# Softmax stage of a hybrid decoder layer: the first group first, the halo in slots of its own within the fourth group, diagonal key blocks alternating with full ones

## The edit

The halo no longer stands ahead of the first group. Its scores come in two halves (key blocks of the one bank and of the other), each in a slot of its own in the rotation, at the 9th and 13th step after the end of group 3; its values come in two parts of two heads each, again in slots, at the 18th and 22nd step, from where ScalarE copies them to raw; its denominator and norm stand at the 26th and 33rd step. Its exponentials lie in the second buffer of the running sum PaccP, which group 5 uses next. The groups begin at once: block 0 waits for the last values of V, block 1 for the last normalised q, block 2 for the last turn of q and k, whose TensorE product is now issued between blocks 1 and 2. Within a group the diagonal blocks now alternate with the last full ones: with kd the first diagonal block, the order is 0 to kd-6, then kd, kd-5, kd+1, kd-4, kd+2, kd-3, kd+3, kd-2, kd-1. The first group, with 8 blocks, takes 0, 4, 1, 5, 2, 6, 7, 3. The number and sizes of the groups' instructions stay the same.

```diff
@@ -389,11 +389,11 @@
     Wo = sb(rs_, "Wo", [128, 8 * 1024], BF16, side="right")
     NPT = 5
     osum = sb(ph, "osum", [128, 512], F32)
-    hPT = osum[:, :].bitcast(BF16)
     PT = bufs(ph, "PT", NPT, [128, 1024], BF16)
     raw = sb(ph, "raw", [128, 1024], F32)
     PaccP = bufs(ph, "PaP", 2, [128, 1024], BF16)
     PaccO = bufs(ph, "PaO", 2, [128, 1024], BF16)
+    hPT = PaccP[1]
     rec = sb(ph, "rec", [128, 1024], F32)
     rms = sb(ph, "rms", [128, 512], F32)
...
@@ -810,52 +810,76 @@
 
     groups = [None] + [(hp, 512 * gq, 4 + 8 * gq) for hp in range(4) for gq in range(4)]
     NG = len(groups)
-    pairs = [(g, kb) for g in range(1, NG) for kb in range(groups[g][2] + 4)]
+
+    def key_order(kd):
+
+
+        if kd == 4:
+            return [0, 4, 1, 5, 2, 6, 7, 3]
+        n = kd - 5
+        return list(range(n)) + [kd, n, kd + 1, n + 1, kd + 2, n + 2, kd + 3, n + 3, n + 4]
+
+    pairs = [(g, kb) for g in range(1, NG) for kb in key_order(groups[g][2])]
     NP = len(pairs)
     g_last = {g: n for n, (g, kb) in enumerate(pairs)}
-    g_last[0] = -1
+    g_first = {g: min(n for n, (g1, kb) in enumerate(pairs) if g1 == g) for g in range(1, NG)}
+    first_old = {g: min(n for n, (g1, kb) in enumerate(pairs) if g1 == g and kb < 4) for g in range(1, NG)}
+    first_new = {g: min(n for n, (g1, kb) in enumerate(pairs) if g1 == g and kb >= 4) for g in range(1, NG)}
+    AFTER = 3
+    CLOSED = [g for g in range(1, AFTER + 1)] + [0] + list(range(AFTER + 1, NG))
+
+    def closed_before(g):
+
+        n = CLOSED.index(g)
+        return CLOSED[n - 1] if n > 0 else None
+
     last_of_head = {hp: max(p for p, (g, kb) in enumerate(pairs) if groups[g][0] == hp) for hp in range(4)}
-    first_of_7 = min(p for p, (g, kb) in enumerate(pairs) if kb >= 28 or groups[g][1] >= 1536)
-    den_step = {g_last[g] + 3: g for g in range(NG)}
-    ms_step = {g_last[g] + 11: g for g in range(NG)}
+    e = g_last[AFTER]
+    hS_step = {e + 9: 0, e + 13: 1}
+    hm_step = {t + 3: j for t, j in hS_step.items()}
+    hO_step = {e + 18: 0, e + 22: 1}
+    den_step = {g_last[g] + 3 if g else e + 26: g for g in range(NG)}
+    ms_step = {g_last[g] + 11 if g else e + 33: g for g in range(NG)}
 
     def pair_off(p):
         g, kb = pairs[p]
         return max(0, (kb - groups[g][2]) * 128)
 
-    def at_walk(halo_score, score, halo_value, value, den, ms):
-
-        halo_score()
+    def at_walk(halo_score, score, halo_value, value, den, ms, turn):
+
         score(0)
         score(1)
+        turn()
         score(2)
         for t in range(NP + 11):
             if t + 3 < NP:
                 score(t + 3)
-            if t == 1:
-                halo_value()
+            if t in hS_step:
+                halo_score(hS_step[t])
             if 1 <= t <= NP:
                 value(t - 1)
+            if t in hO_step:
+                halo_value(hO_step[t])
             if t in den_step:
                 den(den_step[t])
             if t in ms_step:
                 ms(ms_step[t])
 
...
-    uses = [e for e in ev if e[0] not in ("O", "hO")]
+    uses = [e for e in ev if e[0] != "O"]
...
     def dve_at_walk(halo_mask, acc, raw, o, mix):
-        halo_mask()
-        raw(0)
         for t in range(NP + 13):
             if t < NP:
                 acc(t)
-            if t + 2 in den_step and t > 0:
+            if t in hm_step:
+                halo_mask(hm_step[t])
+            if den_step.get(t + 2, 0) > 0:
                 raw(den_step[t + 2])
             if t - 3 in den_step:
...
@@ -1380,18 +1409,23 @@
             dn_bank_free(5)
         P.matmul(df_rot[0][:, a0:512], lhsT=rotT, rhs=turn_in[g % 2][:, a0:512], start=True, stop=True).then_inc(df_pe.sem, 1)
 
-    def pe_halo_score():
-
-        ps = slot(("hS",))
+    def h_keys(j):
+
+        return [kb for kb in range(HKB) if h_at(kb) // 512 == j]
+
+    def pe_halo_score(j):
+
+        ps = slot(("hS", j))
+        keys = h_keys(j)
+        P.wait_ge(at_act.sem, slot_free(("hS", j)))
         for sm, v in turned(df_last[6] // 4):
             P.wait_ge(sm, v)
-        P.wait_ge(df_dve.sem, df_dve.at["qn", NDF - 1])
-        for kb in range(HKB):
+        for kb in keys:
             w = h_cols(kb)
             for hp in range(4):
                 c = h_at(kb) + hp * w
                 q = by_map(qTh[:, hp * 2 * NHT:(hp + 1) * 2 * NHT])[:, :, 2 * h_seg(kb):NHT]
-                ins = P.matmul(by_map(ps[:, c:c + w]), lhsT=kTd[:, hp * 4096 + kb * 128:hp * 4096 + (kb + 1) * 128], rhs=q, start=(c % 512 == 0), stop=(hp == 3 and kb in (19, HKB - 1)))
+                ins = P.matmul(by_map(ps[:, c:c + w]), lhsT=kTd[:, hp * 4096 + kb * 128:hp * 4096 + (kb + 1) * 128], rhs=q, start=(kb == keys[0] and hp == 0), stop=(kb == keys[-1] and hp == 3))
         ins.then_inc(at_pe.sem, 1)
 
...
@@ -1399,28 +1433,34 @@
         hp, q0, kd = groups[g]
         off = pair_off(p)
         ps = slot(("S", p))
-        if use_n["S", p] >= 3:
-            P.wait_ge(at_act.sem, slot_free(("S", p)))
-        elif p == 0:
+        if p == 0:
+            P.wait_ge(df_act.sem, df_act.at["v", NB - 1])
+        elif p == 1:
+            P.wait_ge(df_dve.sem, df_dve.at["qn", NDF - 1])
+        elif p == 2:
             P.wait_ge(df_dve.sem, df_dve.at["u1", NGR - 1])
         else:
-            P.wait_ge(df_act.sem, df_act.at["v", NB - 1])
-        if p == first_of_7:
-            for sm, v in turned(NGR - 1):
+            P.wait_ge(at_act.sem, slot_free(("S", p)))
+        if hp == 0 and p == g_first[g]:
+            for sm, v in turned(df_last[2 * (q0 // 512) + 1] // 4):
                 P.wait_ge(sm, v)
         for m in range(2):
             lo, hi = 64 * m, 64 * m + 64
             ins = P.matmul(ps[:, m * 512 + off:(m + 1) * 512], lhsT=kTd[lo:hi, hp * 4096 + kb * 128:hp * 4096 + (kb + 1) * 128], rhs=qTd[lo:hi, hp * 2048 + q0 + off:hp * 2048 + q0 + 512], start=True, stop=True)
         ins.then_inc(at_pe.sem, 1)
 
-    def pe_halo_value():
-        P.wait_ge(at_dve.sem, at_dve.at[("hm",)])
-        for hp in range(4):
+    def pe_halo_value(j):
+
+        ps = slot(("hO", j))
+        P.wait_ge(at_act.sem, slot_free(("hO", j)))
+        for i in range(2):
+            P.wait_ge(at_dve.sem, at_dve.at["hm", i])
+        for hp in (2 * j, 2 * j + 1):
             for kb in range(HKB):
                 w = h_cols(kb)
                 c = h_at(kb) + hp * w
-                out = by_map(pO[:, hp * 2 * NHT:(hp + 1) * 2 * NHT])[:, :, 2 * h_seg(kb):NHT]
-                ins = P.matmul(out, lhsT=Vd[:, kb * 512 + hp * 128:kb * 512 + (hp + 1) * 128], rhs=by_map(hPT[:, c:c + w]), start=(hp == 0 and kb == 0), stop=(hp == 3 and kb == HKB - 1))
+                out = by_map(ps[:, hp * 2 * NHT:(hp + 1) * 2 * NHT])[:, :, 2 * h_seg(kb):NHT]
+                ins = P.matmul(out, lhsT=Vd[:, kb * 512 + hp * 128:kb * 512 + (hp + 1) * 128], rhs=by_map(hPT[:, c:c + w]), start=(hp == 2 * j and kb == 0), stop=(hp == 2 * j + 1 and kb == HKB - 1))
         ins.then_inc(at_pe.sem, 1)
 
     def pe_value(p):
@@ -1431,17 +1471,16 @@
             P.wait_ge(at_dve.sem, at_dve.at["m", p])
         else:
             P.wait_ge(at_act.sem, at_act.at["P", p])
-        if kb == 0:
+        if p == g_first[g] and g > 1:
             P.wait_ge(at_dve.sem, at_dve.at["raw", g - 1])
         for m in range(2):
-            ins = P.matmul(pO[:, m * 512 + off:(m + 1) * 512], lhsT=Vd[:, kb * 512 + hp * 128:kb * 512 + (hp + 1) * 128], rhs=PT[p % NPT][:, m * 512 + off:(m + 1) * 512], start=(kb == 0), stop=(kb == kd + 3))
+            ins = P.matmul(pO[:, m * 512 + off:(m + 1) * 512], lhsT=Vd[:, kb * 512 + hp * 128:kb * 512 + (hp + 1) * 128], rhs=PT[p % NPT][:, m * 512 + off:(m + 1) * 512], start=(p == g_first[g]), stop=(p == g_last[g]))
         ins.then_inc(at_pe.sem, 1)
...
@@ -1542,8 +1581,8 @@
     def pe_program():
         P.wait_ge(ident_in, 16)
         pe_dn()
-        df_walk(pe_df_proj, pe_df_norm, pe_df_values, pe_df_turn)
-        at_walk(pe_halo_score, pe_score, pe_halo_value, pe_value, pe_den, pe_ms)
+        df_walk(pe_df_proj, pe_df_norm, pe_df_values, lambda g: pe_df_turn(g) if g < NGR - 1 else None)
+        at_walk(pe_halo_score, pe_score, pe_halo_value, pe_value, pe_den, pe_ms, lambda: pe_df_turn(NGR - 1))
         P.wait_ge(wo_in, 16 * 8)
         for ob in range(NOB):
             pe_wo(ob)
...
@@ -1848,9 +1887,18 @@
         A.wait_ge(df_pe.sem, df_pe.at["v", b])
         A.activation(out=Vd[:, b * 512:(b + 1) * 512], in_=df_v[b % 2][:, :], func=AF.Copy).then_inc(df_act.sem, 1)
 
-    def act_halo():
-        A.wait_ge(at_pe.sem, at_pe.at[("hS",)])
-        A.activation(out=hPT[:, :], in_=slot(("hS",))[:, :], func=AF.Exp, scale=0.125).then_inc(at_act.sem, 1)
+    def act_halo_exp(j):
+
+        hf = slice(j * 512, (j + 1) * 512)
+        A.wait_ge(at_pe.sem, at_pe.at["hS", j])
+        A.activation(out=hPT[:, hf], in_=slot(("hS", j))[:, hf], func=AF.Exp, scale=0.125).then_inc(at_act.sem, 1)
+
+    def act_halo_raw(j):
+
```

(78 more changed lines are left out.)

## The computation

```python
def diff_attention(q, k, v, lam):     # q, k (B, S, 2H, 64); v (B, S, H, 128); H = 4, S = 4096
    def block(args):
        q_blk, start = args
        s = jnp.einsum('bhqd,bhkd->bhqk', q_blk, kt).astype(f32) * scale
        q_pos = start + jnp.arange(DF_BLOCK)
        s = jnp.where(key_pos[None, :] <= q_pos[:, None], s, -jnp.inf)
        p = jax.nn.softmax(s, axis=-1).reshape(B_, H, 2, DF_BLOCK, S_)
        a = p[:, :, 0] - lam * p[:, :, 1]
        return jnp.einsum('bhqk,bhkv->bhqv', a.astype(vt.dtype), vt)
...
h = x + mix @ w_out                     # mix: both groups of heads, each after an RMS norm
u = causal_dwconv(rms_norm(h) @ w_up)   # reaches two positions back
h = h + (silu(gate) * up) @ w_down
```

## Where the time went without the edit

| | |
|---|---|
| time, median of 3 runs | 1821.91 us (1821.43 to 1823.02) |
| profiled execution, its own time | 1824.64 us |
| its span on the slowest core | 1822.8 us (cores 1813.0 to 1822.8) |
| PE busy | 1603.5 us (88%) |
| DVE busy | 1372.4 us (75%) |
| ACT busy | 1285.5 us (71%) |
| exponentials of the groups (PT<-slot), ACT | 320, 277.5 us, mean 997 ns |
| value products of the groups (pO<-PT,Vd), PE | 613 seen, 180.1 us, mean 373 ns |
| score products of the groups (slot<-qTd,kTd), PE | 640, 121.5 us, mean 377 ns |

### One profiled run, no edit

The page is one execution under the profiler, slowest core; times in us unless marked ns, Lnnn a source line. Parts: engine busy times, 40 slices in busy tenths (PEclk is TensorE's granted clock), DMA queues, the critical chain, the costliest instruction groups (busy, mean ns, idle before and its releaser), DMA issues.

```text
span 1822.8 us, 28176 instructions; the slowest of 8 cores (1813.0 to 1822.8 us)
## 1 busy us (share of the span) xinstructions
PE 1603.5 (88%) x10263; PEld 918.5 (50%) x10396; DVE 1372.4 (75%) x2558; ACT 1285.5 (71%) x2358; POOL 380.0 (21%) x507
## 2 busy tenths in 40 slices
PE   3788898889898988988989888888979999999998
PEld 2566676776677667333432222222435555555554
DVE  3897989899898977233468888887568777777775
ACT  4888888898998976555679899997344444444443
POOL 2543434344443552100030000020011000000000
PEclk9799989999998988989989999999999999999999
DMA  9610110202010050433290000020899422262211
GB/s 224 106 41 23 49 59 1 70 9 74 1 47 24 1 85 10 90 87 87 54 158 1 1 1 1 36 24 23 213 247 186 135 70 70 71 148 67 80 70 58
DMA packets 68493, 127.72 MB, mean 70 GB/s; under 512 B 27368, under 2 KB 39656, under 8 KB 66308
## 3 DMA queue, kind: packets, MB, share of 16 engines
q1 hardware_dynamic: 43412, 86.55, 15.6%
q0 software_dynamic: 24944, 39.37, 12.8%
HBM read 110.68 MB, written 34.60 MB: 80 GB/s over the span
## 4 chain that ended last, share of the span: by engine, by line
PE 41%; DVE 28%; ACT 17%; DMA 6%; issue 5%; POOL 2%; SPq 1%; DVEq 0%; ACTq 0%; POOLq 0%
PE upps L72 12%; PE downps L72 8%; DVE acc L84 7%; PE coreps L72 6%; ACT PT L107 6%; DVE uacc L84 4%; PE dfps L72 3%; PE pO L72 3%; PE slot L72 3%; DVE MR L80 3%; ACT L107 2%; PE projps L72 2%; PE dfv L72 2%; DVE PaO L80 2%; DVE acc L88 2%
## 5 line engine op out<-in xcount | busy, mean ns | idle before, releaser
L107 ACT ACTIVATE uacc<-upps,pp_s 128x384 f32<-128x384 f32 (+1 forms) x264 | 164.2, 635 | 236.8 <-PE upps L72 198.0
L84 DVE SCALAR_TENSOR_TENSOR uacc<-upps,pp_s,uacc 128x384 f32<-128x384 f32 (+1 forms) x528 | 271.1, 570 | 19.5 <-ACT uacc L107 19.5
L107 ACT ACTIVATE PT<-slot 128x1024 bf16<-128x1024 f32 (+1 forms) x320 | 277.5, 997 | 10.5 <-PE slot L72 10.2
L84 DVE SCALAR_TENSOR_TENSOR acc<-stg,pp_s,acc 128x512 f32<-128x512 f32 x240 | 210.9, 891 | 0.8
L72 PE MATMUL pO<-PT,Vd 128*128 128x512 bf16 (+3 forms) x613 | 180.1, 373 | 27.7 <-DVE raw L92 17.5
L72 PE MATMUL coreps<-MR,L 128*128 128x256 f32 (+3 forms) x896 | 157.6, 302 | 39.7 <-DVE MR L80 7.9
L72 PE MATMUL projps<-xnT,wbuf 128*128 128x512 bf16 x731 | 183.0, 392 | 7.4 <-ACT rsb L107 2.5
L80 DVE TENSOR_TENSOR PaO<-PaO,PT 128x1024 bf16<-128x1024 bf16 (+3 forms) x240 | 164.2, 684 | 17.9 <-ACT PT L107 12.4
L107 ACT ACTIVATE MR<-coreps 128x256 fp32r<-128x256 f32 (+1 forms) x320 | 131.0, 438 | 38.6 <-PE coreps L72 19.5
L72 PE MATMUL downps<-Wd,act 128*128 128x512 bf16 x682 | 153.7, 384 | 4.9 <-DVE act L80 3.5
L72 PE MATMUL upps<-hnT,wup 128*128 128x386 bf16 (+2 forms) x1056 | 156.0, 309 | 1.5 <-DVE uacc L84 1.5
(11 more groups left out here) (236 smaller groups left out, 2903.4 us busy)
## 6 DMA issues: line engine op xcount, KB each, us to landing
out<-ht SPq DMA_DIRECT2D x48, 512.0 KB, 4.6
ht<-out SPq DMA_DIRECT2D x32, 512.0 KB, 3.6
xt<-xl SPq DMA_DIRECT2D x24, 512.0 KB, 4.2
xs<-xnT SPq DMA_DIRECT2D x8, 1024.0 KB, 4.1
wbuf<-w_in POOLq DMA_DIRECT2D x56, 128.0 KB, 6.5
xr<-xl SPq DMA_DIRECT2D x13, 512.0 KB, 5.6
Wd<-w_down POOLq DMA_DIRECT2D x22, 256.0 KB, 14.1
wup<-w_up POOLq DMA_DIRECT2D x16, 352.0 KB, 35.0
```

What stands on the lines that cost most here:

```text
L84: return self.on(self.engine.scalar_tensor_tensor(*a, **k), last)
L107: return self.on(self.engine.activation(*a, **k), last)
```

## Measured

The kernel needs nearly the same time, 0.4% less.

The ratio of the changed kernel's time to the time before is 0.996, with a 95% interval of 0.9947 to 0.9972: 0.4% faster, or some 7 us of 1822.26 us (median of 9 runs beside it). The median of all nine runs of the changed kernel, 1818.78 us, also counts three slow executions of up to 1974.67 us, in which the granted clock was lower on one die or both and which the ratio leaves out; the other six have a median of 1816.24 us. The profiled execution took 1819.09 us.

The account below looks back on a forecast made before the run. The prediction took ScalarE, running the exponentials one behind the other, to bound the softmax stage. Its terms, 8 + 8 - 2.5 - 0.5 = 13 us saved, gave 1809 us, range 1802 to 1816.

Parts of the forecast that it names:

- The entry: At the softmax stage's start: exponentials begin about 4 us sooner and two other ScalarE gaps go, about 8 us off.
- The halo's products in the fourth group: Halo's 6.3 us of products run in four pieces in the fourth group, adding an estimated 2.5 us of ScalarE waits.
- The group ends: Where four diagonal blocks stand together: alternating narrow with full blocks evens load, saving 8 of about 16 us ScalarE waits.
- The later close: At the stage's end: the last block is a full one, so the stage closes about 0.5 us later.
- The other side: Halo pieces and output copy starve TensorE in new places, clock falls as often, entry's gain lost: 1826 us; slower 0.03.

## Review

### Why the prediction was right in its sign and range, and too large in its size

The forecast was 1809 us, 13 us less, from four terms: 8 at the entry, 8 at the group ends, less 2.5 for the halo's products and 0.5 for a later close. Measured were about 7 us less: 0.996 of 1822.26 us is 1815 us, 1 us inside the stated range of 1802 to 1816 us, and the ratio's interval (0.9947 to 0.9972, so 1812.6 to 1817.2 us) reaches past its upper end. **The main cause of the gain is that the first group no longer waits behind the halo and the last turn of q and k.** From the last copy of V to the first group's denominator it was 23.7 us and is 13.3 us; 4.5 us of this come back in the fourth group, where the halo now stands. With the entry and the halo changed and the key blocks in plain order, the kernel ran at 0.9963 (0.9951 to 0.9976) of the time before, as fast as with the whole change; with the alternating order alone it ran at 1.0012 (0.9998 to 1.0026). How much of the entry's gain is the halo's and how much the last turn's, no run separates.

- **The entry, 8 us: right.** ScalarE idled 5.0, 2.88 and 1.15 us at the entry before, and 0.68, 0.43 and 0.40 us after. The first denominator comes 10.4 us sooner: all idle times up to it sum to 9.8 us in the slowest core before and to 1.5 us in that after, 8.3 us less; 1.5 us are the halo's own ScalarE work (1.02 + 0.22 + 0.26), which only moved; the rest is not taken apart. The granted clock in the first 10 us of the stage was 0.58 in the slowest core before and 0.65 to 0.74 in the others, and is 1.00 or 0.83 after.
- **The halo's products in the fourth group, 2.5 us: right.** The group takes 36.1 us; with the same order and no halo inside it took 31.2. With 16 in place of 224 of these products it took 33.8, so the products cost 2.3 us. The other 2.6 are the halo's work on ScalarE and around it, which the forecast rightly left out of both sides: it stood at the entry before, and the 10.4 us there count it as gained.
- **The group ends, half of 16 us: wrong, and this step alone made the forecast too large.** The forecast read ScalarE's waits at the group ends as a matter of uneven load, to be evened by putting narrow and full blocks in turn, and took half of them as the gain, a share that no row showed. The waits were there: between the first and the last denominator ScalarE idled 17.8 us by its timeline (median over the cores). The order alone left 17.6 of them. On balance it brought nothing: the stage took 359.8 us with or without it where the halo stood first, and 354.7 with against 353.7 without where the halo had moved. In the long groups it gained 0.3 to 0.8 us each (24.3 to 24.0, 31.6 to 31.2, the last 28.5 to 27.7). In the three later groups of 16 key blocks it lost 1.3 to 1.7 us each (from 19.0 to 20.3, 20.6 and 20.7): their first diagonal block moved up to where VectorE has just closed the group before and GpSimd squares its result. The mask took 1.13 us in place of 0.28, TensorE waited 1.94 us, and the granted clock fell from 0.96 to 0.50. With plain order in these groups alone the intervals were 19.0 again and the stage 5.4 us shorter, 349.3. With the square cut to 32 columns the alternating order took 18.5 us for these groups and made the stage shorter than plain order did, 343.0 against 346.0 (about 2 us of the 3 are the order's), and ScalarE's idle time was 9.2 us against 12.4, where it was 19.6 and 19.5 with the full square.

  In the 8-block groups the small steps of VectorE meet the square in either order: beside it an addition for the denominator took 1.23 us in place of 0.42 before, and 1.09 in place of 0.29 after. They kept their fall of the clock and their 11 to 12 us; with the narrow square they took 9.2 to 10.8. The stretch from which the forecast read the uneven load, 4 us with TensorE busy for 1.51, was such a place: GpSimd's square stood in it with 1.04 us, and the forecast passed over it.
- **The later close, 0.5 us: wrong in sign.** The last group became shorter, 28.5 to 27.7 us, with a full block at the end.
- **The other side**, in which the clock falls as often as before and more than eats the entry's gain, to 1826 us, came in half: a second fall did come at three places, but behind masks and not behind the halo's pieces (the slowest core's granted clock was 1.00 from 964 to 1002 us, where they run), and it ate about what the order gained elsewhere.

The stage became 5.1 us shorter in the profiled executions, the time about 7 with an interval of 5 to 10 us; the difference lies inside that interval, and no cause outside the stage was looked for.

### What to carry to other kernels

Work that a later stage does not need soon should not stand at the entry of a stage whose bottleneck engine is idle there: in a full stretch the halo cost 4.9 us; with it and the last turn at the entry, the first group closed 10.4 us later. Before small dependent steps are spread out, look at what the engines that make them do at the new place: a mask of 0.28 us next to another engine's square became 1.13 us, and the stall behind it also cost the matmul clock. Idle time summed over a stage is no gain until the row that ends each wait is named; half of such a sum was a guess.

### What was not expected of the hardware

- A VectorE tensor-tensor instruction on bf16 tiles in SBUF (128x256) took 1.13 us in place of 0.28 while GpSimd ran a tensor-tensor from SBUF for 1.35 us, and ended 0.15 us behind it. With that instruction cut to 0.55 us the mask took 0.33.
- A stall of 1.94 us of TensorE between stretches of full work was followed by a granted clock of 0.50; one of 1.14 us at the same place was not. One long stall is not the only way there: before the change the clock fell to 0.50 behind 4 us in which TensorE was busy 1.51 and none of its waits was longer than 1.19 us. At 0.50 two value products took 1.04 us in place of 0.60, and in the windows behind the stall ScalarE was busy 0.47 and 1.31 of 2 us. With the full square the mask took 0.8 us longer than with the cut one, and its group 2.1 us longer (20.6 against 18.5 us).
- Cutting the square to 32 columns was worth more than the whole change: it took the stage from 354.7 to 343.0 us (0.8 us of that at the last group's norm), where the change had taken it from 359.8 to 354.7, and the kernel with both ran at 0.9904 (0.987 to 0.9938) of the time before, against 0.996 with the change alone. That kernel leaves out part of the norm; whether the square can be done elsewhere at less cost was not tried.
